# Two column blocks instead of three in the late products of half the cores, other blocks in the last product, and a GpSimd sum

**Profile.** How to read it: one execution, slowest core, us unless ns; L and a number is a source line. 1 busy time by engine, 2 the same in 40 slices (tenths; PEclk the granted TensorE clock), 3 DMA queues, 4 the chain that set the end, 5 groups by cost and what they waited for, 6 DMA issues and landing times.

```text
span 1641.4 us, 31909 instructions; the slowest of 8 cores (1632.6 to 1641.4 us)
## 1 busy us (share of the span) xinstructions
PE 1587.8 (97%) x12250; PEld 1150.6 (70%) x12250; DVE 766.3 (47%) x1686; ACT 443.9 (27%) x962; POOL 65.8 (4%) x127
## 2 busy tenths in 40 slices
PE   3999999999999999999999999999999999999995
PEld 2788888666676656567777777777777777777773
DVE  3678665888877555645622222222222222222456
ACT  3542322787832222222212000120001200012221
POOL 2000000000000000000000000000000000000000
PEclk8999999999999999999999999999999999999998
DMA  9853343342444433672554435444364443644413
GB/s 246 214 133 92 82 78 59 61 78 51 78 74 80 75 58 74 115 232 52 104 103 78 78 64 108 86 78 78 59 121 79 78 78 64 116 79 78 78 53 139
DMA packets 28651, 153.13 MB, mean 93 GB/s; under 512 B 3184, under 2 KB 9488, under 8 KB 12496
## 3 DMA queue, kind: packets, MB, share of 16 engines
...
## 4 chain that ended last, share of the span: by engine, by line
PE 93%; DVE 3%; ACT 1%; issue 1%; DMA 0%; DVEq 0%; SPq 0%; ACTq 0%
PE psum L1351 25%; PE psum L1365 24%; PE psum L1066 9%; PE psum L1020 7%; PE psum L1218 6%; PE psum L1329 6%; PE psum L1253 5%; PE psum L1165 3%; PE psum L1010 2%; PE psum L998 1%; PE psum L1247 1%; DVE arena L2136 1%; DVE arena L1814 0%; DMA arena<-cst 0%; PE psum L1291 0%
## 5 line engine op out<-in xcount | busy, mean ns | idle before, releaser
L1365 PE MATMUL psum<-arena 128*128 128x256 bf16 (+2 forms) x3072 | 412.1, 297 | 0.0
L1351 PE MATMUL psum<-arena 128*128 128x256 bf16 (+2 forms) x3072 | 411.9, 297 | 0.0
L1365 PEld LDWEIGHTS psum<-arena 128*128 128x128 bf16 x3072 | 300.6, 98 | 110.3 <-issue 0.2
L1351 PEld LDWEIGHTS psum<-arena 128*128 128x128 bf16 x3072 | 300.6, 98 | 109.8 <-issue 0.2
L1684 ACT ACTIVATE arena<-psum 128x384 f32<-128x384 f32 (+2 forms) x192 | 83.1, 433 | 632.3 <-PE psum L1351 629.9
L2111 DVE TENSOR_TENSOR arena<-arena 128x384 bf16<-128x384 f32 (+2 forms) x192 | 93.2, 486 | 312.8 <-ACT arena L1684 312.7
L2121 DVE TENSOR_TENSOR arena<-arena,psum 128x256 f32<-128x256 f32 (+2 forms) x192 | 92.2, 482 | 251.7 <-PE psum L1365 250.6
L1066 PE MATMUL psum<-arena 128*128 128x372 bf16 (+3 forms) x1056 | 163.5, 308 | 0.2 <-DVE arena L1957 0.2
L1066 PEld LDWEIGHTS psum<-arena 128*128 128x128 bf16 x1056 | 100.9, 97 | 48.3 <-issue 0.5
L1020 PE MATMUL psum<-arena 128*128 128x256 bf16 (+1 forms) x1008 | 116.1, 274 | 0.0
L1218 PE MATMUL psum<-arena 128*128 128x256 bf16 (+2 forms) x768 | 109.1, 297 | 0.0
...
## 6 DMA issues: line engine op xcount, KB each, us to landing
...
arena<-w_xs POOLq DMA_DIRECT2D x8, 1024.0 KB, 11.1
arena<-w_k POOLq DMA_DIRECT2D x8, 1024.0 KB, 13.1
arena<-w_out POOLq DMA_DIRECT2D x8, 1024.0 KB, 12.0
...
```

The costliest lines, as they stand in the source:

```text
L1351: m = t.matmul(bank(b, width(bl)), lhsT=W(name)[:, dc, f * 128:(f + 1) * 128], rhs=hnT[:, dc, cols(bl)], start=dc == 0, stop=dc == 15)
L1365: m = t.matmul(bank(b, width(bl)), lhsT=W(f"d{fb}{2 * (d // 4) + fc // 8}")[:, fc % 8, (d % 4) * 128:(d % 4 + 1) * 128], rhs=uT[:, fc, col ...
```

**Starting point.**

| what | value |
|---|---|
| time, median of 3 runs | 1643.76 us |
| the profiled execution's own time | 1642.96 us |
| its span (core 7, the slowest) | 1641.4 us |
| spans of even cores | 1632.6 to 1633.9 us |
| spans of odd cores | 1640.8 to 1641.4 us |
| TensorE busy (core 7) | 1587.8 us, 97% |
| VectorE, ScalarE, GpSimd busy (core 7) | 766.3, 443.9, 65.8 us |
| chain that ended last | PE 93%, DVE 3%, ACT 1%, issue 1% |

**Computes.**

```python
def reference(x, ...):
    h = x
    h = h + hybrid_mixer(rmsnorm(h, norm_mix_w), w_in, ..., w_out)
    h = h + squared_relu_mlp(rmsnorm(h, norm_mlp_w), w_up, w_down)
    return rmsnorm(h, norm_final_w)

def squared_relu_mlp(h, w_up, w_down):          # w_up 2048 x 8192, w_down 8192 x 2048
    u = jax.nn.relu(jnp.einsum('bsd,df->bsf', h, w_up))
    return jnp.einsum('bsf,fd->bsd', u * u, w_down)

def rmsnorm(x, w):
    xf = x.astype(jnp.float32)
    y = xf * lax.rsqrt(jnp.mean(xf * xf, axis=-1, keepdims=True) + EPS)
    return (y * w.astype(jnp.float32)).astype(x.dtype)
```

**Change tried.** After the mixer an odd core has two token blocks (512 and 432) in place of three, and even cores keep theirs. The last dn round and the last norm use another list of blocks: 384, 384, 208 and 128 on even cores, 512, 304 and 128 on odd ones, and now go block by block from d = 4 on. The additions ad3 go from VectorE to GpSimd, in an order of their own (sums3). Scratch buffers grow to the widest block. The lists of order of all engines are new, in the earlier stages as well; here only the ends of an odd core's TensorE and VectorE lists are shown, and where width(bl) and cols(bl) merely became LATE[bl][1] and late(bl), lines are left out.

```diff
+LATE_OF = {0: [(0, 384), (384, 384), (768, 336)], 1: [(0, 512), (512, 432)]}
+ENDS_OF = {0: [(0, 384), (384, 384), (768, 208), (976, 128)], 1: [(0, 512), (512, 304), (816, 128)]}
...
-            dn.3.8.1@2 ms3.0@6 dn.3.9.1@7 dn.3.10.1@5 dn.3.11.1@1 dn.3.12.1@4 dn.3.13.1@0 dn.3.14.1@3 dn.3.15.1@6
-            dn.3.8.2@2 dn.3.9.2@7 ms3.1@5 dn.3.10.2@1 dn.3.11.2@4 dn.3.12.2@0 dn.3.13.2@3 dn.3.14.2@6 dn.3.15.2@5 ms3.2@2
+            dn.3.5.1@5 ms3.0@3 dn.3.6.1@6 dn.3.7.1@0 dn.3.8.1@4 dn.3.9.1@2 dn.3.10.1@7 dn.3.11.1@1 dn.3.12.1@5 dn.3.13.1@3
+            dn.3.14.1@6 dn.3.15.1@0 dn.3.4.2@4 dn.3.5.2@2 dn.3.6.2@7 ms3.1@1 dn.3.7.2@5 dn.3.8.2@3 dn.3.9.2@6 dn.3.10.2@0
+            dn.3.11.2@4 dn.3.12.2@2 dn.3.13.2@7 dn.3.14.2@1 dn.3.15.2@5 ms3.2@3
...
-            dn.3.9.2 dn.3.10.2 ad3.8.2 dn.3.11.2 ad3.9.2 dn.3.12.2 ad3.10.2 dn.3.13.2 ad3.11.2 dn.3.14.2 ad3.12.2
-            dn.3.15.2 ad3.13.2 ad3.14.2 ad3.15.2 out.0.2 out.1.2 out.2.2 out.3.2 out.4.2 out.5.2 out.6.2 out.7.2 out.8.2
-            out.9.2 out.10.2 out.11.2 out.12.2 out.13.2 out.14.2 out.15.2
+            dn.3.13.2 out.8.1 dn.3.14.2 out.9.1 out.10.1 dn.3.15.2 out.11.1 out.12.1 out.13.1 out.14.1 out.15.1 out.0.2
+            out.1.2 out.2.2 out.3.2 out.4.2 out.5.2 out.6.2 out.7.2 out.8.2 out.9.2 out.10.2 out.11.2 out.12.2 out.13.2
+            out.14.2 out.15.2
         """,
...
+    LATE, ENDS = LATE_OF[core], ENDS_OF[core]
+    NL, NE = len(LATE), len(ENDS)
+    wl = max(n for _, n in LATE)
...
-    rl = [at(pos_s + 1536 * k, [384], F32) for k in range(3)]
-
-    def norm_scratch(p):
-
-        return [[at(p + 4608 * j + 1536 * k, [384], F32) for k in range(3)] for j in range(3)]
-
-    sq2, sum2, root2 = norm_scratch(pos_x + 16 * N)
-    sq3, sum3, root3 = norm_scratch(pos_b)
+    rl = [at(pos_s + 4 * wl * k, [wl], F32) for k in range(3)]
+
+    def norm_scratch(p, n):
+
+        t = [at(p + 4 * wl * k, [wl], F32) for k in range(3 + 2 * n)]
+        return t[0:3], t[3:3 + n], t[3 + n:]
+
+    sq2, sum2, root2 = norm_scratch(pos_x + 16 * N, NL)
...
+    def ends(fb, b):
+
+        t0, n = (ENDS if fb == 3 else LATE)[b]
+        return slice(t0, t0 + n)
+
+    def over(fb, b):
+
+        return max(k for k, (t0, _) in enumerate(LATE) if t0 < ends(fb, b).stop)
...
+    sums3 = [(d, b) for d in range(1, 4) for b in range(NE)] + [(d, b) for b in range(NE) for d in range(4, 16)]
...
-            w.wait_ge(mt_ok, max(nth[("mt", c, half)] for c in range(*BLOCKS[bl]) for half in range(2)) + 1)
+            w.wait_ge(mt_ok, max(nth[("mt", c, half)] for c in range(late(bl).start // 128, (late(bl).stop + 127) // 128)
+                                 for half in range(2)) + 1)
             b = bank_of[s] = banks.take(s, "D")
             for n, fc in enumerate(list(range(8, 16)) + list(range(8))):
-                m = t.matmul(bank(b, width(bl)), lhsT=W(f"o{2 * (d // 4) + fc // 8}")[:, fc % 8, (d % 4) * 128:(d % 4 + 1) * 128],
-                             rhs=mixT[fc // 8][:, fc % 8, cols(bl)], start=n == 0, stop=n == 15)
+                m = t.matmul(bank(b, LATE[bl][1]), lhsT=W(f"o{2 * (d // 4) + fc // 8}")[:, fc % 8, (d % 4) * 128:(d % 4 + 1) * 128],
+                             rhs=mixT[fc // 8][:, fc % 8, late(bl)], start=n == 0, stop=n == 15)
...
         def dn(s):
             _, fb, d, bl = s
+            o = ends(fb, bl)
             for k in range(2):
                 loaded(f"d{fb}{2 * (d // 4) + k}")
-            w.wait_ge(u_ok, nth[("up", fb, 7, 1, bl)] + 1)
+            w.wait_ge(u_ok, nth[("up", fb, 7, 1, over(fb, bl))] + 1)
             b = bank_of[s] = banks.take(s, "D")
             for fc in range(16):
-                m = t.matmul(bank(b, width(bl)), lhsT=W(f"d{fb}{2 * (d // 4) + fc // 8}")[:, fc % 8, (d % 4) * 128:(d % 4 + 1) * 128],
-                             rhs=uT[:, fc, cols(bl)], start=fc == 0, stop=fc == 15)
+                m = t.matmul(bank(b, o.stop - o.start), lhsT=W(f"d{fb}{2 * (d // 4) + fc // 8}")[:, fc % 8, (d % 4) * 128:(d % 4 + 1) * 128],
+                             rhs=uT[:, fc, o], start=fc == 0, stop=fc == 15)
             m.then_inc(dn_done, 1)
             banks.until(b, dn_ok, nth[s] + 1)
-            if d % 4 == 3 and bl == NB_ - 1:
+            if d % 4 == 3 and bl == (NE if fb == 3 else NL) - 1:
                 for k in range(2):
                     slots.release(f"d{fb}{2 * (d // 4) + k}", dn_done, nth[s] + 1)
 
         def ms3(s):
             bl = s[1]
-            w.wait_ge(sum3_ok, nth[("ad3", 15, bl)] + 1)
+            w.wait_ge(sum3_ok, sums3.index((15, bl)) + 1)
             b = bank_of[s] = banks.take(s, "S")
-            t.matmul(bank(b, width(bl)), lhsT=ones, rhs=sum3[bl][:, 0:width(bl)], start=True, stop=True).then_inc(ms3_done, 1)
+            t.matmul(bank(b, ENDS[bl][1]), lhsT=ones, rhs=sum3[bl][:, 0:ENDS[bl][1]], start=True, stop=True).then_inc(ms3_done, 1)
             banks.until(b, ln3_ok, bl + 1)
 
...
         def sq3_(s):
             _, d, bl = s
-            k = width(bl)
+            k = ENDS[bl][1]
             w.wait_ge(dn_ok, nth[("dn", 3, d, bl)] + 1)
             if d == 0:
                 w.wait_ge(up_done, count["up"])
                 out = sum3[bl][:, 0:k]
             else:
-                n = nth[("ad3", d, bl)]
+                n = sums3.index((d, bl))
                 if n >= 3:
                     w.wait_ge(sum3_ok, n - 2)
                 out = sq3[n % 3][:, 0:k]
-            a.activation(out=out, in_=hT[d][:, cols(bl)], func=AF.Square, scale=2048.0 ** -0.5).then_inc(sq3_ok, 1)
+            a.activation(out=out, in_=hT[d][:, ends(3, bl)], func=AF.Square, scale=2048.0 ** -0.5).then_inc(sq3_ok, 1)
 
...
         def dn(s):
             _, fb, d, bl = s
             w.wait_ge(dn_done, nth[s] + 1)
-            o = hT[d][:, cols(bl)]
+            k = ends(fb, bl)
+            o = hT[d][:, k]
             if fb:
-                w.wait_ge(dn_ok, nth[("dn", fb - 1, d, bl)] + 1)
+                w.wait_ge(dn_ok, nth[("dn", fb - 1, d, over(3, bl) if fb == 3 else bl)] + 1)
             else:
                 w.wait_ge(hn_ok, count["hn"])
-            v.tensor_tensor(out=o, in0=o, in1=bank(bank_of[s], width(bl)), op=ALU.add).then_inc(dn_ok, 1)
-
-        def ad3(s):
-            _, d, bl = s
-            n = nth[s]
-            o = sum3[bl][:, 0:width(bl)]
-            w.wait_ge(sq3_ok, nth[("sq3", d, bl)] + 1)
-            if d > 1:
-                w.wait_ge(sum3_ok, nth[("ad3", d - 1, bl)] + 1)
-            v.tensor_tensor(out=o, in0=o, in1=sq3[n % 3][:, 0:width(bl)], op=ALU.add).then_inc(sum3_ok, 1)
+            v.tensor_tensor(out=o, in0=o, in1=bank(bank_of[s], k.stop - k.start), op=ALU.add).then_inc(dn_ok, 1)
 
...
+        for d, bl in sums3:
+            o = sum3[bl][:, 0:ENDS[bl][1]]
+            n = sums3.index((d, bl))
+            w.wait_ge(sq3_ok, nth[("sq3", d, bl)] + 1)
+            if d > 1:
+                w.wait_ge(sum3_ok, sums3.index((d - 1, bl)) + 1)
+            g.tensor_tensor(out=o, in0=o, in1=sq3[n % 3][:, 0:ENDS[bl][1]], op=ALU.add).then_inc(sum3_ok, 1)
...
-            q.dma_start(out=io["y"][d, :, cols(bl)], in_=hT[d][:, cols(bl)]).then_inc(y_out, 16)
-        w.wait_ge(y_out, 16 * 16 * NB_)
+            q.dma_start(out=io["y"][d, :, ends(3, bl)], in_=hT[d][:, ends(3, bl)]).then_inc(y_out, 16)
+        w.wait_ge(y_out, 16 * 16 * NE)
```

More of the change, by code:

```diff
@@ L41 @@
[L41 to L55, removed]
@@ new lines @@
+            up.0.0.1.0@4 ms2.2@1 up.0.0.0.1@0 up.0.0.1.1@6 up.0.1.0.0@3 up.0.1.1.0@7 up.0.1.0.1@5 up.0.1.1.1@2
+            up.0.0.0.2@4 up.0.0.1.2@1 up.0.1.0.2@0 up.0.1.1.2@6 up.0.2.0.0@3 up.0.2.0.1@7 up.0.2.0.2@5 up.0.2.1.0@2
+            up.0.2.1.1@4 up.0.2.1.2@1 up.0.3.0.0@0 up.0.3.0.1@6 up.0.3.0.2@3 up.0.3.1.0@7 up.0.3.1.1@5 up.0.3.1.2@2
+            up.0.4.0.0@4 up.0.4.0.1@1 up.0.4.0.2@0 up.0.4.1.0@6 up.0.4.1.1@3 up.0.4.1.2@7 up.0.5.0.0@5 up.0.5.0.1@2
+            up.0.5.0.2@4 up.0.5.1.0@1 up.0.5.1.1@0 up.0.5.1.2@6 up.0.6.0.0@3 up.0.6.0.1@7 up.0.6.0.2@5 up.0.6.1.0@2
@@ L124 @@
+            dn.3.7.3@6 dn.3.8.3@0 dn.3.9.3@3 dn.3.10.3@7 dn.3.11.3@5 dn.3.12.3@2 dn.3.13.3@4 dn.3.14.3@1 dn.3.15.3@6
+            ms3.3@0
         """,
@@ new lines @@
+            sq3.3.1 sq3.3.2 sq3.3.3 sq3.4.0 sq3.5.0 sq3.6.0 sq3.7.0 sq3.8.0 sq3.9.0 sq3.10.0 sq3.11.0 sq3.12.0 sq3.13.0
+            sq3.14.0 sq3.15.0 sq3.4.1 root3.0 sq3.5.1 sq3.6.1 sq3.7.1 sq3.8.1 sq3.9.1 sq3.10.1 sq3.11.1 sq3.12.1 sq3.13.1
+            sq3.14.1 sq3.15.1 sq3.4.2 sq3.5.2 root3.1 sq3.6.2 sq3.7.2 sq3.8.2 sq3.9.2 sq3.10.2 sq3.11.2 sq3.12.2 sq3.13.2
+            sq3.14.2 sq3.15.2 sq3.4.3 sq3.5.3 root3.2 sq3.6.3 sq3.7.3 sq3.8.3 sq3.9.3 sq3.10.3 sq3.11.3 sq3.12.3 sq3.13.3
+            sq3.14.3 sq3.15.3 root3.3
@@ new lines @@
+            dn.3.8.0 dn.3.9.0 dn.3.10.0 dn.3.11.0 dn.3.12.0 dn.3.13.0 dn.3.14.0 dn.3.15.0 dn.3.4.1 dn.3.5.1 out.0.0
+            out.1.0 out.2.0 dn.3.6.1 out.3.0 out.4.0 out.5.0 dn.3.7.1 out.6.0 out.7.0 out.8.0 out.9.0 dn.3.8.1 out.10.0
```

(89 more changed lines are left out.)

807 lines of the change are left out of this document (371 added, 436 removed).

**After the run.** The edit hardly moved the run time (-0.44%).

The change runs at 0.9956 of the time before, 95% interval 0.9939 to 0.9972: some 7 us of 1644. The plain median of its four executions, 1669.82 us, holds two in which the cores of one die ran at a lower clock; the ratio leaves them out, and the other two took 1636.23 and 1637.6 us. The profiled execution took 1637.6 us.

What follows compares the result with a forecast made beforehand. The prediction took TensorE to bound the late stages. For the odd cores, which end last, 4.7 us less from matmuls, 6 less from the tail and 1.5 more gave -9 us: 1634 us, range 1626 to 1643.

Steps and rivals of the forecast that it cites:

- the ranking of the cores: Whole kernel: odd cores end last, by 7 us before the change; even cores, with only their tail cut, end near 1630.
- the sum: Odd cores: 4.7 us less from matmuls, 6 less from the tail, 1.5 more for the last down product; -9 us.
- The matmul term: Odd cores' output, up and first three down products: 2048 fewer matmuls at a fixed 2.3 ns each save 4.7 us.
- The 128-column matmuls: Last down product: 128-column matmuls stay cheap, 56 ns each; 1 to 2 us more allowed.
- The tail term: Core 7's end, 18.9 us long: shorter output multiplies and a shorter wait for the sum of squares save some 6 us.
- The two savings that the forecast names: Core 7's tail: output multiplies fall from 7.2 to about 4.3 us, and the wait falls to about 3 us.
- 5 us of store: End of core 7: 5 us of store follow the output multiplies; the forecast named no saving there.
- The rival: Last block: a 128-column GpSimd addition over 1.5 us paces it, giving 1645 us, not faster; no chance of its own given.

Runs made afterwards that it cites:

- run 2048: Not a run label: "run" is the verb here; after the change the odd cores execute 2048 matmuls fewer over the same columns.

**Why the prediction was right on the whole, and wrong in its tail.**

The forecast was 1634 us with 1626 to 1643; the change runs at 0.9956 (0.9939 to 0.9972) of 1644 us, about 1636.8. Direction, limiting engine and the ranking of the cores were right, and even cores ended at 1627.4 to 1630.6 us, near the 1630 forecast. For the odd cores the sum had 9.2 us less; core 7 has 6.9. That it came so near is in part luck: the products gained 1.7 us more than forecast, the tail 4.0 us less.

**Main cause.** The odd cores, which end last, run 2048 matmuls fewer over the same columns. In the three rounds that held 1536 of them this takes 3.8 us off (611.84 us instead of 615.67, on every odd core within 0.02 us), 2.5 ns for each matmul removed and more than half of what core 7 gains. With all of the change but its last round the kernel took 0.9962 (0.9947 to 0.9977) of the time before; there the products of core 7 end 5.8 us earlier, and the tail behind them is the old one. The rest of that lead is made ahead of the rounds, where in the change the first up product of core 7 comes 2.2 us earlier. The new order of the mixer alone, in the old three blocks, gave 0.9991 (0.9981 to 1.0001) and brought that product forward by 0.9 us, so that by itself it is not the main source; what the order and the two blocks bring together there was not run apart.

**The matmul term (2.3 ns each for 2048, so 4.7 us) had the mechanism and nearly the size right**: 2.5 ns measured, for the 1536 of the three rounds. (The 2.3 came out low because the 1537 matmuls counted in 205 us include some that lie across the edges: at the 133.6 ns of the three rounds, 205 us hold 1534.) The 256 taken out of the output product show no gain, and there something was missed. The product's first block now needs four chunks of 128 tokens instead of two, so that none of it runs between the last transposes of the mixer's output any more. TensorE waits 3.99 us in one piece there, and the granted clock is 0.50 (1.2 GHz) from 689 to 696 us, where it stayed at 1.00 before. From the mixer's last product (transposes aside) to the first up product it now is 112.9 us on core 7 instead of 111.3. In the other direction the new order brought the mixer's end forward by 3.8 us (3.0 to 4.7 on the odd cores), which the sum did not hold either. All told the products of core 7 end 4.9 us earlier: 2.2 at the first up product and 3.8 in the three rounds, less 1.1 in the first up round and the last down product. The forecast had 3.2 (4.7 less 1.5).

**The 128-column matmuls (1 to 2 us more) were priced too high.** They start every 55.8 ns, 2.5 ns above their 53.3 ns of columns, which is what the wider ones pay too.

**The tail term (6 us less) was mis-sized: 2.0 us on core 7, from end of products to end of span (18.9 to 17.0 us; 1.0 to 2.4 us on the other odd cores).** The two savings that the forecast names make 4.3 us and not 6: 2.9 for the multiplies, 1.4 for the wait. But the step that failed is the one that took the "5 us of store" behind the last multiply as fixed. What lies ahead of it came as forecast or better: multiplies of 4.29 us (4.3 forecast), the wait for the last sum down from 4.37 to 2.25 us (about 3 forecast), and from the end of the products to the last multiply 8.0 us instead of 13.6. Then the stores became the tail: 9.0 us from the last multiply to the end instead of 5.3. Two causes were shown; the first makes most of the growth.

- A store of one tile costs SyncE 0.47 us. The last block's multiplies came every 0.45 to 0.49 us before and come every 0.27 us now, so the issues fall behind them. On even cores the time from last multiply to end rose from 2.5 to 5.1 us, and with the last block's stores shared between SyncE and ScalarE it went down to 2.1 us. The Trainium skill says ("DMA: Bandwidth & Descriptors", section "Issuing engines are not separate DMA queues") that starting DMAs from several engines saves only the time of starting them, usually small beside the transfer; the trace agrees on what is saved, and here that was 3 of 5 us.
- Store issues that ran beside a load of instructions took 0.82 us in the mean and up to 1.9 us. On core 7 eight such loads fall in 7 us of the last stores, since each engine of an odd core that is done jumps over the even cores' program. With the two programs swapped these loads left the odd cores' tail, and they ended 5.1 to 5.4 us behind the last multiply instead of 8.5 to 10.3, while even cores went from 5.1 to 8.0 and more. The time did not move, as the first matmul of the odd cores then came 3 to 4 us later. The Trainium skill has the rule ("Runtime: NRT & Kernel Launch", section "Instruction fetch mechanics"): a taken branch out of the prefetched window makes the engine fetch its target by DMA before it can go on. The trace agrees: the loads went with the jump from one kind of core to the other.

The second cause is not new with the change. In the kernel before, the odd cores ended 4.8 to 5.6 us behind their last multiply and the even cores 2.5, with 48 store issues beside a load at 0.71 us in the mean and the 336 others at 0.37. The "5 us of store" thus already held some 2.9 us of it on core 7, by the difference from the even cores. Of the 3.7 us by which core 7's stores grew, the even cores' growth puts 2.6 on the issue rate and leaves about 1 for the loads (an estimate from these differences).

**The rival (a GpSimd addition above 1.5 us that paces the last block) did not come:** 0.56 us each, and with the additions back on VectorE the kernel took 0.9952 (0.9937 to 0.9967), not to be told from the change.

**The last round as a whole** gave 0.9982 (0.9972 to 0.9992) alone: some 3 us, where the forecast had 4.5 (6 less 1.5). The two parts alone add up to more than the change gave (6.2 and 3.0 us against 7.2); the intervals allow that, and no run settles whether they overlap. Shared stores and swapped programs were not run together.
